# Unit-matrix products on TensorE ahead of the spread of a group's sums

## The edit

In the gathers G = 0, 1 and 2, in every group but the first that has stages beside it, TensorE waits four times for a count of finished down rows of group n-1 and multiplies the unit matrix with itself twice behind each wait, ahead of `move(n - 1)`. The products go into columns of the bank of `move` that nobody reads. The helper `keep_busy` is added and not called.

```diff
+            def keep_busy(b, n):
+
+                for _ in range(n):
+                    pe.matmul(b[:, 0:P], ident[:, :], ident[:, :], start=True, stop=True)
...
+                def beside_down(g, G=G):
+
+                    for j in range(1, GROUP, 2):
+                        pe.wait_ge(down_done, 8 * g + (P * G + j))
+                        for _ in range(2):
+                            pe.matmul(ps[:, MOVE, 3 * P:4 * P], ident[:, :], ident[:, :], start=True, stop=True, skip_group_check=True)
+
                 def group(n, stages_a=()):
+                    if (beside_a or beside_b) and G < 3 and n:
+                        beside_down(n - 1)
                     if not is_group(n, 0):
                         move(n - 1)
                         run_stages(stages_a)
```

## The program it belongs to

```python
def one(args):                                   # a block of 128 tokens
    hh, ee, gg = args                            # ee: 128 expert numbers per token
    a = jnp.einsum("tkd,td->tk", peer_down[ee], hh, preferred_element_type=jnp.float32)
    act = (gg * jax.nn.gelu(a)).astype(hh.dtype)
    return jnp.einsum("tk,tkd->td", act, peer_up[ee])
```

## Where the time went without the edit

| what | value |
|---|---|
| time, median of 3 | 4029.2 us (4026.47 to 4032.19) |
| the profiled execution | 4024.1 us, its span 4022.3 us |
| mean granted TensorE clock | 0.847 |
| busy: TensorE, VectorE, GpSimd, ScalarE | 70%, 58%, 38%, 22% of the span |
| moved by DMA | 1156.98 MB, 288 GB/s over the span |
| adding up rows on TensorE, line 1107 | 807.9 us busy, 899.3 us idle before |
| multiplying down rows on VectorE, line 2117 | 924.6 us busy, 495.1 us idle before |

### Its profile

How to read it: one execution, slowest core, us unless ns; L and a number is a source line. 1 busy time by engine, 2 the same in 40 slices (tenths; PEclk the granted TensorE clock), 3 DMA queues, 4 the chain that set the end, 5 groups by cost and what they waited for, 6 DMA issues and landing times. The chain is left out here.

```text
span 4022.3 us, 44924 instructions
## 1 busy us (share of the span) xinstructions
PE 2814.5 (70%) x15034; PEld 1771.7 (44%) x15034; DVE 2346.2 (58%) x5129; ACT 883.9 (22%) x2061; POOL 1517.4 (38%) x1757
## 2 busy tenths in 40 slices
PE   5999764657774554556688443344389979999999
PEld 2576531233340231122246100000069869798898
DVE  2313788555568766545434776665455776565565
ACT  1301111120111011111131101101133543334433
POOL 0001566555656656666601666666610000000000
PEclk8999887778887776878889677677799989999999
DMA  6576899989999999999925999999955415455444
GB/s 264 213 264 244 339 400 353 359 332 367 396 380 358 368 344 356 365 381 391 392 94 213 364 366 360 363 365 361 360 200 190 147 58 186 173 187 183 151 163 157
DMA packets 274187, 1156.98 MB, mean 288 GB/s; under 512 B 31057, under 2 KB 31825, under 8 KB 235602
## 3 DMA queue, kind: packets, MB, share of 16 engines
q0 software_dynamic: 221184, 805.40, 52.6%
q1 hardware_dynamic: 52818, 349.25, 23.8%
HBM read 1153.49 MB, written 1.05 MB: 287 GB/s over the span
## 5 line engine op out<-in xcount | busy, mean ns | idle before, releaser
L1107 PE MATMUL ps<-rows,diag 128*32 128x512 f32 x3072 | 807.9, 762 | 899.3 <-DMA rows<-in_peer_up,iup 723.1
L2117 DVE CUSTOM_DVE_ANT_0 rows<-rows,ps 128x1024 f32<-128x1024 f32 x768 | 924.6, 1220 | 495.1 <-DMA rows<-in_peer_down,idown 406.6
L2604 POOL DMA_INDIRECT rows<-in_peer_down,idown x768 | 733.6, 955 | 573.5 <-PE ps L1107 344.8
L2604 POOL DMA_INDIRECT rows<-in_peer_up,iup x768 | 730.7, 951 | 311.7 <-issue 199.9
L1107 PEld LDWEIGHTS ps<-rows,diag 128*32 128x32 f32 x3072 | 135.0, 124 | 1512.3 <-DMA rows<-in_peer_up,iup 1166.6
L1169 PE MATMUL ps<-hT_hi,w_hi 128*128 128x256 f32 x1600 | 453.9, 284 | 8.9 <-DVE hT_lo L2258 8.9
L1171 PE MATMUL ps<-hT_lo,w_hi 128*128 128x256 f32 x1600 | 453.4, 283 | 0.0
L1170 PE MATMUL ps<-hT_hi,w_lo 128*128 128x256 f32 x1600 | 451.4, 282 | 0.0
L2679 POOL TENSOR_TENSOR ss<-nwt,minus_half 128x1 f32<-128x1 f32 x24 | 13.2, 551 | 1072.7 <-DVE nwt L1861 1072.7
L2248 DVE TENSOR_TENSOR w_lo<-wring,w_hi 128x2048 fp32r<-128x2048 f32 x120 | 274.7, 2292 | 110.8 <-ACT w_hi L1704 109.4
L1169 PEld LDWEIGHTS ps<-hT_hi,w_hi 128*128 128x128 f32 x1600 | 305.9, 191 | 11.0 <-issue 10.9
(11 more groups left out here) (319 smaller groups left out, 3808.7 us busy)
## 6 DMA issues: line engine op xcount, KB each, us to landing
wring<-in_wgu SPq DMA_DIRECT2D x66, 1024.0 KB, 4.9
wring<-in_wdn SPq DMA_DIRECT2D x33, 1024.0 KB, 4.8
wring<-in_wG SPq DMA_DIRECT2D x29, 1024.0 KB
rows<-in_wmod SPq DMA_DIRECT2D x27, 1024.0 KB, 8.3
wring<-in_wpq SPq DMA_DIRECT2D x24, 1024.0 KB
rows<-in_wgu SPq DMA_DIRECT2D x22, 1024.0 KB, 4.8
wring<-in_wmod SPq DMA_DIRECT2D x21, 1024.0 KB
rows<-in_peer_down,idown POOLq DMA_INDIRECT x768
```

The source lines that it names most:

```text
L1107: ins = pe.matmul(ps[qd:qd + QUAD, UPB + half, :], quad_w[:, j, :], rows[:, j, half * 512:(half + 1) * 512], start=(first and j < QUADS), ...
L2117: dve.tensor_tensor_reduce(out=rows[:, j, :], in0=rows[:, j, :], in1=h_ps, scale=1.0, scalar=0.0, op0=ALU.mult, op1=ALU.add, accum_out=a8[ ...
L2604: pool.indirect_dma_start(out=rows[:, j, :], out_offset=None, in_=table, in_offset=bass.IndirectOffsetOnAxis(ap=offs[:, j:j + 1], axis=0)) ...
```

## Timing with the edit

Slower: a run takes 1.4% more time than it did.

The changed kernel took 4084.27 us (median of 6, 4081.07 to 4094.29) against 4030.2 us (median of 6), a ratio of 1.0135 with a 95% interval of 1.0119 to 1.015: some 54 us slower. The profiled execution took 4082.26 us, its span is 4080.4 us (4022.3 before).

What follows compares the result with a forecast made beforehand. Gathers of expert rows (DMA) were taken to bound the stretch; the change removes nothing and mostly nothing moves, so 4029 + 4 us charged where stages keep TensorE late = 4033 us, range 4013 to 4051.

Steps and rivals of the forecast that it cites:

- the eight products run as one burst: Behind the stages, before the up-row gap: all four down-row waits already met except in the very first group, so no spreading.
- the sums would still start at the low clock: Up-row sums behind the gap: still started at the low clock, 6.32 us against 4.12 elsewhere.
- the price: TensorE ahead of each spread: eight products take 1.8 us at the high clock, 3.6 at the low; 80 to 160 in all.
- the gap of 13.39 us: TensorE idle from 1376.84 to 1390.23 us: shrinks by 2 to 4 us, up rows still end it.
- DMA is full there too, so I charge some 4 us: Where stages keep TensorE late, around 1000 us: products lie on the path, charged some 4 us, giving 4033 us.
- The way to slower: Dozen groups, 900 to 1175 us: burst delays stages VectorE waits on, 12 x 1.8 = 22 us, 4051 us; slower 0.35.

## Looking back

### Why the prediction was wrong

The main cause: while the gathers run, each extra TensorE instruction ahead of a group's spread makes that spread's signal later, nearly whatever its columns. Eight products of only 8 columns each took 4079.5 us against 4031.4, sixteen took 4136.3 against 4031.0, and two products with all the 1024 columns of the change 4048.25 against 4031.4. The trace has 704 records of the eight products, 16 in each of 44 groups, so 352 products: those of the change cost 54 / 352 = 0.15 us each, the narrow ones 48 / 352 = 0.14, at sixteen 105 / 704 = 0.15 us each, though these stand at hundredths of a microsecond in the records, and the wide ones 17 / 88 = 0.19 (by the interval of that run 0.10 to 0.24). A product stands here for its weight loads too; no run parts the two. From the late spread on, the loss is passed round the loop: ScalarE makes the diagonal weights later, TensorE adds the up rows later, the slots come free later, and GpSimd fetches the next down rows later (its wait for the sums rose from 205.9 to 270.6 us; with the two wide products it was 234.0, with sixteen narrow ones 308.7). DMA, which bounds this stretch, fell from 368 to 341 GB/s between 800 and 1200 us.

Point by point:

- That the eight products run as one burst, because the down rows they wait for are long done, was right: 16 records in 2.05 us ahead of the spread at 603.50 us, within 2.2 us in 41 of 44 groups, and the four waits without the products cost nothing (ratio 0.9999).
- That the sums would still start at the low clock and the clock gain nothing was right: the mean granted clock is 0.845 after 0.847, and a sum that starts behind a gap took 5.90 us after 6.32.
- The step that failed is the price: "half as wide, a product takes about 0.22 us at the high clock", hence 2 to 4 us out of a gap that up rows end anyway, and mostly nothing moves. By the records that price is near (2.05 us for eight, 1.8 forecast). But in this stretch a product's price isn't its columns: the eight cost 54 / 44 = 1.2 us a group of the whole kernel's time, and eight of 8 columns nearly the same. Nor did up rows end the gap of 13.39 us ahead of the sum: its row in the profile put it down to ScalarE's diagonal weights. The records of ScalarE told of it before the change:

```profile
1388.83 0.84 ACT L1577 ACTIVATE h_in<-ps,hbg 128x256 f32<-128x256 f32 x2 [16.84 <-remote]
1389.56 0.18 ACT L1638 ACTIVATE act_moved<-ps 128x8 f32<-128x8 f32 x1
```

A stage that ended at 1376.66 us by TensorE's records was read by ScalarE only at 1388.83 us, after 16.84 us of idling, and the moved factors at 1389.56 us, 12.7 us behind a spread that seemed over. By the semaphore times of the trace the first up row of that sum had landed at 1382.32 us (the eighth only at 1391.37, so that the rows were close behind). A gap that already consists of late TensorE signals is no slack for more TensorE instructions.
- The second failed step: "DMA is full there too, so I charge some 4 us". That DMA is full was no reason to charge little: with later signals its share between 800 and 1200 us went from 0.95 to 0.89.
- The way to slower that was named, a dozen groups with a burst of 1.8 us each, put the largest loss in the right place (the second gather lost 37 of some 60 us) for the wrong reason: 1.8 us of columns cost only a fraction, as the two wide products show.

What holds TensorE back stays open. The Trainium skill, "NOTIFIC — the notification-queue block", section 7.1, says that the block which writes the engines' records never loses one inside it but holds its producer up; that would charge by the instruction, as measured, but no run here shows what the engine waited for. Instructions that reach TensorE late would charge so too. The DMA rows of the changed kernel speak against it without settling it: from 602 to 629.5 us, while TensorE issued record by record, a single packet of the kind "instruction" was moved, 8 KB at 614.3 us. Every timed execution here was a recorded one, so no run tells what the change costs an execution that isn't recorded. Nor was the load of the gathers taken away; that it has a part is read from the same trace alone, by when its semaphores were raised: all 162 signals of TensorE ahead of 390 us, before the first gather's products, and all 318 behind 3030 us, after the last, come within 0.06 us of the records' ends, in the kernel before as well (162 and 308).

### What to carry to other kernels

Check a TensorE record against the engine that waits for its signal, not against the next record: where the reader starts long after the modelled end, above all with a releaser the profile can't name, TensorE is behind, and an idle stretch on its timeline is not free. In such a stretch count instructions, not columns: if filler or small products must go there, make them few and wide; to keep them out from ahead of a signal that a loop waits for follows from this, but was not tried here. A DMA share near 1 does not mean that the loop which feeds it has slack.

### What the hardware showed that was not expected

- TensorE's signals came up to 17 us behind the modelled ends of their records in the stretch with gathers (603.75 to 620.80 us). The Trainium skill, "Perfetto Trace Analysis", section "Summary: the profiler window per engine type", says that a TensorE record runs to an estimated end, and that the actual end and the way of its semaphore are hidden. The trace agrees: 17 us lie between record and reader here; how they divide between the two isn't shown.
- When TensorE falls behind, it issues one record at a time: 1.39 to 2.11 us apart in the spread at 1437.41 us, whose products of 8 columns else take 0.25 us for all eight records. Such gaps stand ahead of the spread's records 6 times before and 29 times after the change (600 to 1600 us).
- Two products of 512 columns, four records in 1.98 us, passed in one group with the signal 0.07 us behind; sixteen records in 2.05 us left it 17 us behind in another kernel's group at nearly the same place. The time on the engine was the same. On the mean of the 48 groups it is 3.2 us against 6.4.
